# First weight tile of each token projection in token form, with the features of token tile 0 made ahead of those of token tile 1

## What was changed

At the five entries that use `token_norm`, the features of token tile 0 are normalised, turned, modulated and split ahead of those of tile 1. The first weight tile is multiplied with tile 0's columns and then with tile 1's, tokens on the output's partitions; tile 1's tokens are turned by TensorE between, ahead of row 6 of the first pass. VectorE makes low quarter 2 ahead of the last two pieces of tile 0, and low quarter 3 ahead of tile 1's pieces. In the feed-forwards the first tile's hidden values are then turned (`turn_hidden`, as the first feed-forward did before), and in the convolution the first four blocks of the gate are.

```diff
+    def first_tokens(pe, place, x_parts, chunk_arrives=None, beside=None):
         for start, n, parts in weights.sections(pe, 0, 0, 0):
             for c in range(n):
                 row = start + c
+                if chunk_arrives is not None:
+                    chunk_arrives(pe, row)
+                if beside is not None and row == KC - 2:
+                    beside(pe)
                 mm = product(pe, place, [x[:, row, 0:P] for x in x_parts], ...)
...
 token_gate_up, TensorE
-                if row_kept is not None and isinstance(t, int) and t == 0:
-                    row_kept(pe)
-                if by_token and isinstance(t, int) and t == 0:
-                    second_tokens(pe, in_tokens[:, 1], hT, arrive)
+                if isinstance(t, int) and t == 0:
+                    if arrive_first is not None:
+                        first_tokens(pe, in_tokens[:, 0], hT, arrive_first, turn_second)
+                    second_tokens(pe, in_tokens[:, 1], hT, arrive_second)
                     return
-                if by_token and isinstance(t, int) and t == 1:
+                if isinstance(t, int) and t == 1:
                     project_wide(pe, t, j, turn, between=turn_hidden)
                     pe.wait_ge(hidden_made.sem, hidden_made.at(1))
                     return
-                project_wide(pe, t, j, turn, arrive if isinstance(t, int) and t == 0 else None)
+                project_wide(pe, t, j, turn)
...
 token_norm, TensorE
+        def turn_tile(pe, t):
+            for pair in range(KC // 2):
+                if pair % 2 == 0:
+                    pe.wait_ge(x_normed.sem, normed_base + 2 * t + pair // 2 + 1)
+                for c in (2 * pair, 2 * pair + 1):
+                    at = c % 4 * SEQ + t * P
+                    mm = pe.transpose(ps[:, 2 + c // 4, at:at + P],
+                                      normed[:, t, c * P:(c + 1) * P], ident[:])
+                mm.then_inc(pair_turned.sem, 1)
...
                 keep_busy(pe, 3)
-                pe.wait_ge(x_normed.sem, x_normed.at(1))
-                for c in range(KC):
-                    turn(0, c)
-                for pair in range(KC // 2): ...      # tile 1
-                keep_busy(pe, 1)
+                turn_tile(pe, 0)
...
 token_norm, ScalarE (the copy of the gate's row now stands behind this)
-                for at in PIECES: ... act.activation(full[:, c, :], ...)
+                for t in range(TT):
+                    for at in PIECES: ... act.activation(full[:, c, t * P:(t + 1) * P], ...)
...
 token_norm, VectorE
-                for t in range(TT): ...              # normalise
-                for n, at in enumerate(PIECES): ...  # split, 256 tokens wide
-                weights.split_lo(dve, split_first, range(LO_EARLY, QUARTERS))
+                normalise(0)
+                split(0, (0, 1, 2))
+                weights.split_lo(dve, split_first, (LO_EARLY,))
+                split(0, (3,))
+                normalise(1)
+                split(0, (4,))
+                weights.split_lo(dve, split_first, range(LO_EARLY + 1, QUARTERS))
+                split(1, range(len(PIECES)))
...
 token_conv, TensorE
+                if t == 0:
+                    first_tokens(pe, in_tokens[:, 0], hT, arrive_first, turn_second)
+                    second_tokens(pe, in_tokens[:, 1], hT, arrive_second)
+                    continue
                 if t == 1:
                     row_kept(pe)
-                project_features(pe, t, blocks_of(t % 2), hT, chunk_arrives=None if t else arrive)
+                project_features(pe, t, blocks_of(t % 2), hT, arrive=turn_gate if t == 1 else None)
...
 queries_and_keys, TensorE
-            project_tokens(pe, 0, tiles_of(0), hT, chunk_arrives=arrive)
+            first_tokens(pe, ps[:, 0, 0:512], hT, arrive_first, turn_second)
+            second_tokens(pe, ps[:, 0, 512:1024], hT, arrive_second)
```

More of the change, by code:

```diff
@@ L783, in project_features, with project_wide @@
             weights.section_done(mm)
-    def project_wide(pe, t, j, turn, chunk_arrives=None, between=None):
+    def project_wide(pe, t, j, turn, between=None):
         g = weights.group()
@@ L793, in project_wide @@
                 between(pe)
-            for c, b in order(pe, start, n, g.cols // P, chunk_arrives):
+            for c, b in blockwise(n, g.cols // P):
                 both = ps[:, 2 * j + b // 2, b % 2 * 512:(b % 2 + 1) * 512]
@@ L848, in project_tokens @@
             weights.section_done(mm)
-    def first_tokens(pe, place, x_parts):
+    def first_tokens(pe, place, x_parts, chunk_arrives=None, beside=None):
         for start, n, parts in weights.sections(pe, 0, 0, 0):
@@ L2732, in gate_up, with token_gate_up @@
         weights.end()
-    def token_gate_up(block, name, hff, silu, prod, gate, up, lows, arrive, row_kept, by_token):
+    def token_gate_up(block, name, hff, silu, prod, gate, up, lows, entry):
         weights.begin(f"gu_{name}")
-        wide_first = 0 if by_token else 1
+        arrive_first, turn_second, arrive_second, row_kept = entry
         in_tokens = ps[:, 0, :].rearrange("p (m n) -> p m n", m=TT)
@@ L2760, in tile @@
                     return
-                project_wide(pe, t, j, turn, arrive if isinstance(t, int) and t == 0 else None)
+                project_wide(pe, t, j, turn)
             def turn_hidden(pe):
+                if row_kept is not None:
+                    row_kept(pe)
                 pe.wait_ge(unit_free[0].sem, unit_free[0].at(2))
@@ L2783, in tile @@
                    .then_inc(lows_kept.sem, 1)
-                act.wait_ge(gates_added.sem, gates_added.at(wide_first) + t)
+                act.wait_ge(gates_added.sem, gates_added.at(0) + t)
                 act.activation(silu[:, j, :], gate[:, j, :], ACT.Silu).then_inc(act_ready.sem, 1)
@@ L2815, in tile @@
                     split_ahead(dve=dve, tile=(t, j, turn))
-                dve.wait_ge(lows_kept.sem, lows_kept.at(wide_first) + t)
+                dve.wait_ge(lows_kept.sem, lows_kept.at(0) + t)
                 add_halves(gate[:, j, :], j, 0).then_inc(gates_added.sem, 1)
@@ L2823, in tile @@
                 dve.wait_ge(unit_free[j].sem, turn + unit_free[j].at(2))
-                v.n = start + 2 * t - 1 + wide_first
+                v.n = start + 2 * t - 1
                 v.link(dve.tensor_tensor(prod[:, j, :], silu[:, j, :], up[:, j, :], ALU.mult))
@@ L2829, in _ @@
             with_last(11, dve, tile, 1)
-            vec_step.base = start + 21 + wide_first
+            vec_step.base = start + 21
         act_ready.base += 11
-        lows_kept.base += 10 + wide_first
-        gates_added.base += 10 + wide_first
-        hidden_turned.base += 1 - wide_first
+        lows_kept.base += 10
+        gates_added.base += 10
+        hidden_turned.base += 1
         hidden_made.base += 11
@@ L2852, in token_norm @@
         normed = y_tok
+        normed_base, turned_base = x_normed.base, pair_turned.base
+        def turn_tile(pe, t):
[7 more added lines that the diff above has]
+                mm.then_inc(pair_turned.sem, 1)
         def register(block):
-            split_first = weights.first_tile(weights.group()) if parts_y else None
+            split_first = weights.first_tile(weights.group())
             @block.tensor
             def _(pe):
-                if parts_y:
-                    keep_busy(pe, 3)
+                keep_busy(pe, 3)
                 pe.wait_ge(gate_columns_made.sem, gate_columns_made.at(1))
                 broadcast_row(pe, lambda c: bcol[:, c:c + 1], 1).then_inc(gate_row_made.sem, 1)
[L2865 to L2868, removed]
                 keep_busy(pe, 3)
-                pe.wait_ge(x_normed.sem, x_normed.at(1))
-                for c in range(KC):
-                    turn(0, c)
[L2874 to L2879, removed]
-                keep_busy(pe, 1)
+                turn_tile(pe, 0)
             @block.scalar
             def _(act):
-                if parts_y:
-                    root_of_sums(act)
+                root_of_sums(act)
                 weights.split_hi(act, split_first, range(HI_EARLY, QUARTERS))
@@ L2888, in _ @@
                 for t in range(TT):
-                    if parts_y:
-                        act.wait_ge(x_added.sem, x_added.at(t + 1))
+                    act.wait_ge(x_added.sem, x_added.at(t + 1))
                     s_.link(act.activation(rows[:, 1 + t, :], x_tok[:, t, :], ACT.Square,
@@ L2895, in _ @@
                                    bias=eps[:], scale=1.0 / D).then_inc(x_rooted.sem, 1)
+                act.wait_ge(cols_ready.sem, cols_ready.at(1))
+                for t in range(TT):
+                    for at in PIECES:
+                        if at.start % 2 == 0:
+                            act.wait_ge(pair_turned.sem,
+                                        turned_base + t * (KC // 2) + at.start // 2 + 1)
+                        for c in range(at.start, at.stop):
+                            first = c % 4 * SEQ + t * P
```

(78 more changed lines are left out.)

## The program it belongs to

```python
def rmsnorm(x, g):
    return x * lax.rsqrt(jnp.mean(x * x, axis=-1, keepdims=True) + RMS_EPS) * g
def adaln_in(x, g, shift, scale):
    return rmsnorm(x, g) * (1 + scale) + shift
def adaln_out(x, y, g, gate, weight):
    return x + weight * gate * rmsnorm(y, g)
def swiglu(h, w_gu, w_down):             # w_gu: 1024 x 5632
    gu = h @ w_gu
    return (jax.nn.silu(gu[..., :D_FF]) * gu[..., D_FF:]) @ w_down
def short_conv_mixer(h, w_in, w_conv, w_out):
    b, cg, u = jnp.split(h @ w_in, 3, -1)    # 1024 x 3072
    ...
def window_attention_mixer(hx, ...):
    qkv = hx @ w_qkv                         # 1024 x 1536
    ...
```

## The kernel as it stood

| what | value |
|---|---|
| median of 3 runs | 3519.25 us (3514.08 to 3525.2) |
| profiled execution, its own time | 3510.96 us |
| its span | 3509.2 us |
| TensorE matmul busy in the span | 2924.7 us (83%) |
| VectorE busy | 2371.3 us (68%) |
| ScalarE busy | 1048.5 us (30%) |
| last feed-forward's entry: attention's output products end | 3308.5 us |
| first product of its gate-and-up projection starts | 3317.65 us |

### Profiler output for the unedited kernel

One profiled execution on the slowest core, in us unless ns is written; L12 is line 12 of the kernel. 1 busy time (PEld: TensorE's weight loads), 2 busy tenths in 40 slices (PEclk: granted clock), 3 DMA queues, 4 the chain that ended last, 5 costly groups with the idle time before them and its releaser, 6 DMA issues. The chain is left out here.

```text
span 3509.2 us, 39792 instructions
## 1 busy us (share of the span) xinstructions
PE 2924.7 (83%) x14720; PEld 2170.4 (62%) x14720; DVE 2371.3 (68%) x3824; ACT 1048.5 (30%) x1586; POOL 971.5 (28%) x1028
## 2 busy tenths in 40 slices
PE   8899679858599879898599525766899999999999
PEld 6687378346386328685386212222588888887787
DVE  4657966677777756758766885455665665767665
ACT  4444210011100214542100101111254554545653
POOL 0000154565554660000255666666200000000000
PEclk9999689979799999998699758999999999999999
DMA  7765999999999994748999999999654465554253
GB/s 290 279 220 205 421 395 422 416 384 410 359 407 414 401 383 145 290 160 338 358 415 414 410 372 357 371 367 379 241 183 167 155 196 178 177 180 135 76 189 131
DMA packets 224550, 1034.12 MB, mean 295 GB/s; under 512 B 28816, under 2 KB 31376, under 8 KB 166288
## 3 DMA queue, kind: packets, MB, share of 16 engines
q0 software_dynamic: 147456, 536.94, 38.9%
q1 hardware_dynamic: 76944, 495.19, 38.5%
HBM read 1030.98 MB, written 1.05 MB: 294 GB/s over the span
## 5 line engine op out<-in xcount | busy, mean ns | idle before, releaser
L350 DVE TENSOR_TENSOR w_lo<-raw,w_hi 128x1024 fp32r<-128x1024 f32 (+1 forms) x460 | 546.9, 1204 | 417.2 <-ACT w_hi L337 416.0
L2214 POOL DMA_INDIRECT arena_layer<-in_peer_u,arena_layer x512 | 483.5, 944 | 1200.6 <-DVE arena_layer L2124 722.2
L2280 DVE CUSTOM_DVE_ANT_0 arena_layer<-arena_layer,ps 128x1024 f32<-128x1024 f32 x512 | 602.7, 1218 | 150.2 <-DMA arena_layer<-in_peer_u,arena_layer 107.9
L337 ACT ACTIVATE w_hi<-raw 128x1024 fp32r<-128x1024 f32 (+1 forms) x460 | 478.2, 1043 | 578.3 <-PE ps L742 377.3
L2276 DVE SCALAR_TENSOR_TENSOR ps<-arena_layer,ps 128x1024 f32<-128x1024 f32 x336 | 432.9, 1289 | 268.3 <-DMA arena_layer<-in_peer_v,arena_layer 231.5
L2214 POOL DMA_INDIRECT arena_layer<-in_peer_v,arena_layer x512 | 487.8, 953 | 316.2 <-DVE ps L2276 141.7
L798 PE MATMUL ps<-hT,w_hi 128*128 128x512 f32 x1376 | 482.0, 396 | 1.5 <-DVE hT L2932 1.5
L2314 PE MATMUL ps<-arena_layer,parts_context 128*128 128x512 f32 x704 | 352.2, 627 | 143.9 <-DMA arena_layer<-in_peer_v,arena_layer 108.3
L801 PE MATMUL ps<-hT,w_lo 128*128 128x256 f32 x1376 | 384.8, 280 | 0.0
L2314 PEld LDWEIGHTS ps<-arena_layer,parts_context 128*128 128x128 f32 x704 | 124.0, 194 | 369.5 <-issue 338.3
L742 PE MATMUL ps<-parts_context,w_whole 128*128 128x256 f32 x1216 | 271.3, 386 | 48.4 <-issue 30.6
(11 more groups left out here) (403 smaller groups left out, 3507.0 us busy)
## 6 DMA issues: line engine op xcount, KB each, us to landing
raw<-in_ffn_w_gu SPq DMA_DIRECT2D x122, 1024.0 KB
raw<-in_ffn_w_down SPq DMA_DIRECT2D x54, 1024.0 KB
raw<-in_w_ada SPq DMA_DIRECT2D x48, 1024.0 KB
raw<-in_w_in SPq DMA_DIRECT2D x44, 1024.0 KB
raw<-in_w_mod SPq DMA_DIRECT2D x40, 1024.0 KB
w_whole<-in_w_mod SPq DMA_DIRECT2D x32, 1024.0 KB
w_whole<-in_ffn_w_gu SPq DMA_DIRECT2D x32, 1024.0 KB
raw<-in_conv_w_in SPq DMA_DIRECT2D x18, 1024.0 KB
```

What stands on the lines that cost most here:

```text
L337: act.activation(self.hi[:, k, 0:g.chunks(t)[k] * g.cols], self.part(g, t, slot, k // 2, g.starts(t, k), g.starts(t, k + 1)), ACT.Copy).th ...
L350: dve.tensor_tensor(self.lo[:, k, 0:n], self.part(g, t, slot, k // 2, g.starts(t, k), g.starts(t, k + 1)), self.hi[:, k, 0:n].bitcast(F32) ...
L2214: gp.indirect_dma_start(self.grow[:, slot % GR, :], None, self.tables[slot // half_way], bass.IndirectOffsetOnAxis(ap=self.index[:, k:k + ...
L2280: dve.tensor_tensor_reduce(row, row, self.tile, 1.0, 0.0, ALU.mult, ALU.add, cell).then_inc(row_used.sem, 1)
```

## A guess before measuring

TensorE was taken to set the time where the change acts. Five entries at 1.65 us (8.2 us) plus 1.8 us for added transposes summed to 10 us more, giving 3529 us, range 3519 to 3536.

## On the chip

New time over old: 1.0025, so close to no change.

The changed kernel took 3524.81 us (median of 20 runs, 3518.79 to 3531.71) where the kernel before took 3516.16 us (20 runs): a ratio of 1.0025, 95% interval 1.0018 to 1.0032, or 8.65 us more.

What follows compares the result with a forecast made beforehand.

Steps and rivals of the forecast that it cites:

- The first product comes 1.65 us earlier: At the last gate-and-up projection, tile 0's earlier features let TensorE's first product start at about 3316.0 us instead of 3317.65.
- TensorE idles 0.5 us ahead of row 4 and 1.7 us ahead of row 6: In an entry's first tile TensorE waits on VectorE; the tile ends 1.65 us later, 8.2 us over five entries.
- the sum of VectorE's sequence: Tile 0's pieces (about 3.2 us), two low quarters (1.16 us each), tile 1's normalisation (0.88 us) and reciprocal, ending near 3322.3 us.
- Low quarter 3 holds the turning: The product loop waits for low quarter 3 before row 6, and only then turns tile 1, eight blocks in 1.1 us.
- Transposes 0.55 us in each feed-forward and 1.1 us in the convolution, less 0.5 us there: Token form adds four transposes per feed-forward, eight in the convolution; less 0.15 us per feed-forward for cheaper products: 1.8 us.

## Looking back

### Why the prediction was right in its sum and wrong in two of its terms

The prediction was 3529 us (3519 to 3536), slower by 10 us on a base of 3519.25; measured were 3524.81 us and 8.65 us. The direction and the range held. That the sum came out so near is in part luck: the entries with their added transposes cost about half of what was forecast (5.3 us of 10), and a loss that was not forecast filled the gap. Of the 4.2 us between 3529 and 3524.81 us, 3.1 us are the base, which 20 runs put at 3516.16 us.

**The main cause.** Between the first trace of the kernel before and the first of the changed kernel the token phase got 10.4 us longer, in two nearly equal parts. About 5.3 us come from the entries: TensorE stands 1.07 to 1.10 us at each of five entries until VectorE has subtracted low weight quarter 3, and it turns tile 1 and some of the first tile's results between products; 0.4 us of the 5.3 come in behind the last product of the third feed-forward, for a reason that stays open. About 5.1 us come from the products behind the entries, which ran at a longer pitch: the wide tiles (pairs of a 512- and a 256-column product, ten tiles a feed-forward) of two feed-forwards at 353.3 instead of 346.7 ns a pair (2 x 320 pairs x 6.66 ns = 4.3 us), and the down projections of three by 0.26 us each (61.11 to 61.37 us). Turning tile 1 ahead of the wait took 0.8 us off every entry in the trace (the kernel then took 1.0019 of the kernel before, 1.0009 to 1.0029, which the timed runs alone do not tell from 1.0025); that and one added transpose ahead of the wide tiles, with two of three feed-forwards back at the short pitch in its trace, brought the time back to that of the kernel before (1.000, 0.999 to 1.001). The two shares are read from one pair of traces; a second pair differed by 14.1 us, because the third feed-forward, too, ran at the short pitch before, and because attention's entry, after, lost 1.4 us at a lower granted clock. How the 8.65 us of the timed runs divide is not shown.

**"The first product comes 1.65 us earlier."** Right: 1.68 us at the last entry, and nearly the same at the four others.

**"TensorE idles 0.5 us ahead of row 4 and 1.7 us ahead of row 6."** The mechanism was right, the size not. The step that failed is the sum of VectorE's sequence: the prediction let it end at 3322.3 us, 11.6 us behind VectorE's addition that opens the entry (`x_tok`, 3310.68 us before, 3321.80 us after); it ended 11.0 us behind it (3331.57 plus 1.22, less 3321.80). In the timeline a piece's cast starts before the subtraction ahead of it is over, and the next piece follows a low quarter of 1.22 us after 1.14 us; single durations with hand-overs added were too much. The wait ahead of row 4 was 0.2 us, not 0.5, the one ahead of row 6 was 1.07 us (1.2 us if counted from start to start, like the other), not 1.7, and a feed-forward's first tile ended 0.5 to 0.7 us later, not 1.65. The 0.6 us of VectorE's sequence are the larger part of that miss; from low quarter 3 to the tile's end it was 7.8 us (3340.61 less 3332.79), where the prediction had 8.1.

**"Low quarter 3 holds the turning."** Right: with the turning put ahead of that wait, the wait of TensorE for low quarters fell from 5.4 to 1.0 us over the five entries, and the five intervals got 4.0 us shorter together in the traces.

**"Transposes 0.55 us in each feed-forward and 1.1 us in the convolution, less 0.5 us there."** About right: one gap of 0.36 us in each feed-forward, and the convolution's interval 1.1 us longer in all, of which some 0.25 us fall before its first tile ends and the rest into the eight transposes.

**What was left out.** The prediction took the wide tiles behind the first as unchanged. In the first trace of the kernel before, the third feed-forward took 195.5 us where its like took 192.8; one comparison of the three would have shown that the same products run at two pitches. In two traces of the changed kernel all six feed-forwards had the long one, in two traces of the kernel before five of six had the short one.

**What stays open.** What picks the pitch was not settled. It is not the token form or its buffers alone: with a dummy product or a transpose ahead of the wide tiles, a feed-forward in token form ran at the short pitch. But with nothing added all nine in three traces ran at the long one, with a transpose added four of seven ran at the short one, a wait of 2.6 us did not help, and the unchanged kernel before showed both pitches in the same feed-forward. Nor do the timed runs separate the pitch's share: the kernel with the transpose alone took 1.0021 of the kernel before (1.0011 to 1.0032), with one of three feed-forwards at the short pitch in the one trace there is of it.

### What to carry to other kernels

A first tile that starts earlier on half of the data gains only if its producer keeps ahead for the rest: add up the producer's work between the start and the next hand-over, and look at which wait stands ahead of each step in the consumer's program order. Here a step that needed only tile 1's normalisation stood behind a wait for weights, and moving it ahead of that wait took back 4 us in the trace. Compare like stages within one trace before costing a change; where they differ, the stage may have a state of its own, and a difference of that size between two traces is not yet the change's.

### What the runs showed of the hardware

A stream of alternating 512- and 256-column products with no wait in it, at a granted clock of 1.00 (the level of 2.4 GHz), showed more than one repeating pattern: 346.7 ns a pair and 353.3 ns a pair, 1.9% apart, each held over 320 to 352 pairs. The short pitch itself came in two patterns, one pair long (230 and 117 ns from start to start) and two pairs long (231, 113, 232, 118 ns). The first feed-forward of the token phase, which the change does not touch, had the long one in every trace. The Trainium skill, in "TensorE: Matmul & The Clock Gate", section "Back-to-back issue gap", gives N/2.4 + 2.5 ns for an isolated product at the full clock, by which an estimate for the pair would be 325 ns; both pitches measured here are longer than that, and the measurement decides.

The stretch ahead of all changed code differed too, by 4.15 us between the first two traces; its end, VectorE's addition at the first changed entry, came anywhere from 2686.1 to 2697.5 us in the eight traces.

At attention's entry the granted clock fell to 0.50 (the level of 1.2 GHz) for a time in one trace of the changed kernel and stayed at 1.00 in another. TensorE had done the same before in both: it was busy for 0.68 and 0.67 us of the 2.5 us ahead of the entry's first dummy products. A broadcast of 16 products there took 3.22 us instead of 1.95.
